# Seven block products in place of eight, on part of the gate and up projections of a float32 SwiGLU block

## The edit

In 10 of the 11 gate/up pairs of each feed-forward block, the first two chunks of gate and the first two of up (row chunks u = 0 and 1) are taken together. Per u that is a product of 2 by 2 blocks: two token blocks by two row blocks, times two row blocks by the two columns gate and up. It is computed from sums of blocks with seven block products of three matmuls each in place of eight. VectorE forms four sums of weight blocks per u (`weight_forms`), ScalarE and VectorE split them in high and low (`form_split`), and partial results are copied out of and added within PSUM (`seed`). The sums of activations are formed once per feed-forward block (`x_forms`). Consecutive pairs alternate between the PSUM bank sets A and J, and the multiplication of gate and up for one pair moves into the next. The hidden activations are kept unsplit in `H`, and are split while the first column block of down runs. The rings `raw`, `wh` and `wl` keep four buffers each.

```diff
-        silu_g = at("silu_g", 184, [P, T, NCOL])
-        hid = at("hid", 188, [P, T, NCOL])
+        H = at("H", 140, [P, DFF // P, S])
+        form_h = at("form_h", 96, [P, SU, 4, NCOL], F32R)
+        form_l = at("form_l", 112, [P, SU, 4, NCOL], F32R)
+        form = at("form", 128, [P, 4, NCOL])
+        xf_h = at("xf_h", 136, [P, SU, 4, P], F32R)
+        xf_l = at("xf_l", 188, [P, SU, 4, P], F32R)
+        xv = at("xv", 128, [P, SU, CK, S])
+        xf = at("xf", 132, [P, SU, 4, P])
+        hid = at("hid", 184, [P, T, NCOL])
...
+        def pair_order(f):
+
+            columns = sorted(("gate", "up"), key=lambda w: slot((w, f, 0)))
+            return [(w, k) for w in columns for k in range(SU)] + [(w, k) for w in ("gate", "up") for k in range(SU, CD)]
...
+                with sp.Fori(0, (NP - 1) // 2) as i:
+                    for o in range(2):
+                        chunk[0] = pair_chunk(f, o)
+                        col = bass.ds(i * (2 * NCOL) + (1 + o) * NCOL, NCOL)
+                        for which, k in pair_order(f):
+                            load(panel((w1 if which == "gate" else w3)[0], k, col), i, 2 * PAIR, top=(k == 0))
...
+                def product(bank, sh, sl, th, tl, begin, end):
+
+                    nc.tensor.matmul(bank, sl, th, start=begin, stop=False, skip_group_check=True)
+                    nc.tensor.matmul(bank, sh, th, start=False, stop=False, skip_group_check=True)
+                    return nc.tensor.matmul(bank, sh, tl, start=False, stop=end, skip_group_check=True)
+
+                def seven_products(i, o):
+
+                    c, per = pair_chunk(f, o), 2 * PAIR
+                    X = bank_set(o)
+                    t0, t1 = slice(0, P), slice(P, S)
+                    three = [(X[:, 1, 1], 1, 2), (X[:, 1, 0], 0, 0), (X[:, 0, 1], 2, 1)]
+                    for u in range(SU):
+                        r, k = (c + u) % RING, CK * u
+                        pe.wait_ge(high, lin(c + u + 1, i, per))
+                        pe.wait_ge(low, lin(c + u + 1, i, per))
+                        mm = product(X[:, 0, 0], uh[:, k, t0], ul[:, k, t0], wh[:, r, 0], wl[:, r, 0], u == 0, u == SU - 1)
+                        if u == SU - 1:
+                            mm.then_inc(products, 1)
+                        pe.wait_ge(form_high, lin(pair_count(f, o, 2 * SU, 2 * u + 2), i, 4 * SU))
+                        pe.wait_ge(form_low, lin(pair_count(f, o, 2 * SU, 2 * u + 2), i, 4 * SU))
+                        for bank, xs, ws in three:
+                            mm = product(bank, xf_h[:, u, xs], xf_l[:, u, xs], form_h[:, u, ws], form_l[:, u, ws], u == 0, u == SU - 1)
+                            if u == SU - 1:
+                                mm.then_inc(products, 1)
+                    pe.wait_ge(product_kept, lin(pair_count(f, o, 2, 1), i, 4))
+                    for u in range(SU):
+                        r, k = (c + u) % RING, CK * u + 1
+                        product(X[:, 0, 0], uh[:, k, t0], ul[:, k, t0], wh[:, r, 1], wl[:, r, 1], False, False).then_inc(used, 1)
+                    pe.wait_ge(seeded, lin(pair_count(f, o, 3, 2), i, 6))
+                    for u in range(SU):
+                        r = (c + SU + u) % RING
+                        pe.wait_ge(high, lin(c + SU + u + 1, i, per))
+                        pe.wait_ge(low, lin(c + SU + u + 1, i, per))
+                        product(X[:, 1, 0], xf_h[:, u, 3], xf_l[:, u, 3], wh[:, r, 1], wl[:, r, 1], False, False).then_inc(used, 1)
+                    pe.wait_ge(seeded, lin(pair_count(f, o, 3, 3), i, 6))
+                    for u in range(SU):
+                        k = CK * u + 1
+                        product(X[:, 0, 1], uh[:, k, t1], ul[:, k, t1], form_h[:, u, 3], form_l[:, u, 3], False, False)
...
+                def formed_pair(i, o):
+
+                    seven_products(i, o)
+                    for n, which in enumerate(("gate", "up")):
+                        chunk[0] = pair_chunk(f, o) + 2 * SU + n * (CD - SU)
+                        token_chunks((which, f, 0), uh, ul, range(SU, CD), CD - 1, i, 2 * PAIR, banks=bank_set(o)[:, slot((which, f, 0))])
...
+                def split_wait(k):
+                    if k < (NP - 1) * M // CK:
+                        pe.wait_ge(down_high, f * (NP - 1) * M // CK + k + 1)
+                        pe.wait_ge(down_low, f * (NP - 1) * M // CK + k + 1)
...
                 pair()
-                with pe.Fori(1, NP) as j:
-                    pair(j)
-
-                pe.wait_ge(hid_low, turned_before(f + 1))
+                pe.wait_ge(x_form_high, f + 1)
+                pe.wait_ge(x_form_low, f + 1)
+                with pe.Fori(0, (NP - 1) // 2) as i:
+                    for o in range(2):
+                        formed_pair(i, o)
...
+                def keep_hidden(i, o):
+
+                    act.wait_ge(hid_loaded, lin(256 * pair_count(f, o, 1, 1), i, 512))
                     for t in range(T):
-                        a = nc.scalar.activation(in_blocks(hidh[:, bass.ds(i * M, M), t * P:(t + 1) * P]), hraw_blocks(t), ACT.Copy)
-                    a.then_inc(hid_high, 1)
+                        a = nc.scalar.activation(in_blocks(H[:, bass.ds(i * (2 * M) + o * M, M), t * P:(t + 1) * P]), hraw_blocks(t), ACT.Copy)
+                    a.then_inc(hid_kept, 1)
...
+                def down_split(n):
+
+                    act.wait_ge(hid_kept, kept_count(f, n * CK // M + 1))
+                    nc.scalar.activation(hidh[:, n * CK:(n + 1) * CK], H[:, n * CK:(n + 1) * CK], ACT.Copy).then_inc(down_high, 1)
...
+                def form_split(u, h, i, o):
+
+                    act.wait_ge(formed, lin(pair_count(f, o, 3 * SU, 3 * u + (1, 3)[h]), i, 6 * SU))
+                    nc.scalar.activation(form_h[:, u, 2 * h:2 * h + 2], form[:, 2 * h:2 * h + 2], ACT.Copy).then_inc(form_high, 1)
...
+                def formed_pair(i, o):
+                    c, per = pair_chunk(f, o), 2 * PAIR
+                    X = bank_set(o)
+                    form_split(0, 0, i, o)
+                    form_split(0, 1, i, o)
+                    split(c, i, per)
+                    split(c + 1, i, per)
+                    form_split(1, 0, i, o)
+                    form_split(1, 1, i, o)
+                    for u in range(SU):
+                        split(c + SU + u, i, per, slice(1, CK))
+                    act.wait_ge(form_low, lin(pair_count(f, o, 2 * SU, 2 * SU), i, 4 * SU))
+                    act.wait_ge(products, lin(pair_count(f, o, 4, 1), i, 8))
+                    nc.scalar.activation(form[:, 0], X[:, 0, 0], ACT.Copy).then_inc(product_kept, 1)
+                    act.wait_ge(products, lin(pair_count(f, o, 4, 3), i, 8))
+                    nc.scalar.activation(form[:, 1], X[:, 1, 0], ACT.Copy).then_inc(product_kept, 1)
+                    for n in range(2 * SU, GATE_END + AHEAD + 1):
+                        split(c + n, i, per)
+                    act.wait_ge(used, lin(c + GATE_END, i, per))
+                    act.wait_ge(turned_ready, lin(pair_count(f, o, 1, 1), i, 2))
+                    silu(X[:, slot(gate)])
+                    for n in range(GATE_END + AHEAD + 1, PAIR):
+                        split(c + n, i, per)
+                    keep_hidden(i, o)
...
+                def down_split(n):
+
+                    dve.wait_ge(down_high, f * (NP - 1) * M // CK + n + 1)
+                    sl = slice(n * CK, (n + 1) * CK)
+                    nc.vector.tensor_tensor(hidl[:, sl], H[:, sl], hidh[:, sl].bitcast(F32), ALU.subtract).then_inc(down_low, 1)
+
+                def weight_forms(u, i, o):
+
+                    c, per = pair_chunk(f, o), 2 * PAIR
+                    g, v = (c + u) % RING, (c + SU + u) % RING
+                    for n, r in ((u, g), (SU + u, v)):
...
+                    step_of(nc.vector.tensor_tensor(form[:, 0:2], raw[:, v], raw[:, g:v + 1:SU, 0] if g < v else raw[:, g::-SU, 0], ALU.subtract), 1)
+                    step_of(nc.vector.tensor_tensor(form[:, 2], raw[:, v, 1], form[:, 0], ALU.subtract), 2)
+                    step_of(nc.vector.tensor_tensor(form[:, 3], raw[:, g, 1], form[:, 2], ALU.subtract), 3)
...
+                def form_split(u, h, i, o):
+
+                    dve.wait_ge(form_high, lin(pair_count(f, o, 2 * SU, 2 * u + h + 1), i, 4 * SU))
+                    sl = slice(2 * h, 2 * h + 2)
+                    nc.vector.tensor_tensor(form_l[:, u, sl], form[:, sl], form_h[:, u, sl].bitcast(F32), ALU.subtract).then_inc(form_low, 1)
...
+                def seed(i, o):
+
+                    X = bank_set(o)
+                    middle = X[:].rearrange("p s t n -> p (s t) n")[:, 1:3]
+                    dve.wait_ge(products, lin(pair_count(f, o, 4, 2), i, 8))
+                    dve.wait_ge(product_kept, lin(pair_count(f, o, 2, 1), i, 4))
+                    dve.wait_ge(form_low, lin(pair_count(f, o, 2 * SU, 2 * SU), i, 4 * SU))
```

(204 more changed lines are left out.)

31 lines of the change are left out of this document (7 added, 24 removed).

## The computation

```python
D_MODEL, SEQ, D_FF = 2048, 256, 5632

def swiglu(u, w1, w3, w2):
    return (jax.nn.silu(u @ w1) * (u @ w3)) @ w2

def reference(...):
    f = swiglu(rms_norm(h, ffn1_pre_g), ffn1_w1, ffn1_w3, ffn1_w2)
    h = h + 0.5 * rms_norm(f, ffn1_post_g)
    # then pooling mixer + SSD mixer, and cross-attention: not touched by the change
    ...
    f = swiglu(rms_norm(h, ffn2_pre_g), ffn2_w1, ffn2_w3, ffn2_w2)
    return h + 0.5 * rms_norm(f, ffn2_post_g)
```

## The kernel as it stood

| | |
|---|---|
| median of 3 runs | 2698.1 us (2697.16 to 2698.51) |
| profiled execution, its span | 2696.0 us |
| TensorE (PE) busy | 2686.7 us, 100% of the span |
| VectorE (DVE) busy | 1625.4 us, 60% |
| ScalarE (ACT) busy | 1301.4 us, 48% |
| chain of waits that ended last | PE 99%, DVE 1% |
| mean granted TensorE clock | 1.000 |
| the 16 DMA engines, 120 to 522 us | busy share 0.68 to 0.71, 203 to 205 GB/s |

### Profiler output for the unedited kernel

One profiled execution on the slowest core, in us unless ns is written; L12 is line 12 of the kernel. 1 busy time (PEld: TensorE's weight loads), 2 busy tenths in 40 slices (PEclk: granted clock), 3 DMA queues, 4 the chain that ended last, 5 costly groups with the idle time before them and its releaser, 6 DMA issues.

```text
span 2696.0 us, 35440 instructions
## 1 busy us (share of the span) xinstructions
PE 2686.7 (100%) x12324; PEld 2237.9 (83%) x12324; DVE 1625.4 (60%) x1899; ACT 1301.4 (48%) x1484; POOL 433.7 (16%) x771
## 2 busy tenths in 40 slices
PE   9999999999999999999999999999999999999998
PEld 8888888888888888888888888888888888888887
DVE  5555555544577555878888865566565555554444
ACT  5444444444455444455565653455654444444443
POOL 1121212000011100132332301232101212120000
PEclk9999999999999999999999999999999999999999
DMA  7676767666676776777677676777557767676664
GB/s 246 203 210 199 208 201 209 197 198 198 175 199 205 214 218 189 201 205 230 201 214 226 198 208 203 209 237 218 177 182 208 207 202 209 202 209 197 198 196 159
DMA packets 324265, 550.24 MB, mean 204 GB/s; under 512 B 62576, under 2 KB 63472, under 8 KB 323920
## 3 DMA queue, kind: packets, MB, share of 16 engines
q1 hardware_dynamic: 263520, 504.00, 62.4%
q0 software_dynamic: 27840, 41.06, 5.6%
q10 hardware_dynamic: 32816, 4.01, 1.0%
HBM read 519.53 MB, written 2.16 MB: 194 GB/s over the span
## 4 chain that ended last, share of the span: by engine, by line
PE 99%; DVE 1%; ACT 0%; ACTq 0%; issue 0%; DVEq 0%
PE J L716 31%; PE J L717 30%; PE J L722 30%; PE J L797 1%; PE J L754 1%; PE J L757 1%; PE J L756 1%; PE A L1026 1%; PE A L1025 1%; PE J L769 0%; PE A L811 0%; PE J L734 0%; PE J L736 0%; PE J L735 0%; PE A L831 0%; PE A L1036 0%
## 5 line engine op out<-in xcount | busy, mean ns | idle before, releaser
L1655 DVE TENSOR_TENSOR wl<-raw,wh 128x1024 fp32r<-128x1024 f32 x950 | 1155.3, 1222 | 935.3 <-ACT wh L1178 927.3
L1178 ACT ACTIVATE wh<-raw 128x1024 fp32r<-128x1024 f32 x950 | 1002.5, 1060 | 1225.9 <-PE J L722 1120.3
L716 PE MATMUL J<-wh,ul 128*128 128x512 f32 x2512 | 979.9, 390 | 0.0
L717 PE MATMUL J<-wh,uh 128*128 128x512 f32 x2512 | 977.5, 389 | 0.0
L722 PE MATMUL J<-wl,uh 128*128 128x512 f32 x2512 | 671.5, 389 | 0.0
L722 PEld LDWEIGHTS J<-wl,uh 128*128 128x128 f32 x2512 | 471.5, 188 | 98.1
L716 PEld LDWEIGHTS J<-wh,ul 128*128 128x128 f32 x2512 | 471.7, 188 | 97.5
L717 PEld LDWEIGHTS J<-wh,uh 128*128 128x128 f32 x2512 | 471.5, 188 | 97.0
L576 POOL DMA_DIRECT2D hraw<-turned x320 | 173.2, 550 | 734.4 <-DVE turned L1842 727.9
L716 PE MATMUL J<-wh,hidl 128*128 128x512 f32 x680 | 264.7, 389 | 0.0
L717 PE MATMUL J<-wh,hidh 128*128 128x512 f32 x680 | 264.5, 389 | 0.0
(11 more groups left out here) (303 smaller groups left out, 1918.9 us busy)
## 6 DMA issues: line engine op xcount, KB each, us to landing
raw<-in_ffn_w_dram SPq DMA_DIRECT2D x528, 512.0 KB, 4.4
raw<-in_w_in_dram SPq DMA_DIRECT2D x257, 512.0 KB, 4.2
raw<-in_w_ssd_out_dram SPq DMA_DIRECT2D x64, 512.0 KB, 4.2
raw<-in_w_pool_out_dram SPq DMA_DIRECT2D x32, 512.0 KB, 4.2
raw<-in_w_mix_out_dram SPq DMA_DIRECT2D x32, 512.0 KB, 5.9
hraw<-turned POOLq DMA_DIRECT2D x320, 32.0 KB, 4.0
csb<-cs_dram POOLq DMA_DIRECT2D x16, 512.0 KB, 7.5
raw<-in_pool_w_dram SPq DMA_DIRECT2D x8, 512.0 KB, 4.6
```

What stands on the lines that cost most here:

```text
L716: nc.tensor.matmul(o[:, t], b, wh[:, r, kk], start=(k == 0 and kk == 0), stop=False)
L717: nc.tensor.matmul(o[:, t], a, wh[:, r, kk], start=False, stop=False)
L1178: nc.scalar.activation(wh[:, r], raw[:, r], ACT.Copy).then_inc(high, 1)
L1655: nc.vector.tensor_tensor(wl[:, r], raw[:, r], wh[:, r].bitcast(F32), ALU.subtract).then_inc(low, 1)
```

## On the chip

The kernel now needs 1.8% more time.

The changed kernel takes 2747.2 us (median of 4 runs, 2744.7 to 2748.9), against 2697.8 us before: a ratio of 1.0179, 95% interval 1.0166 to 1.0191. It is 49 us slower. The profiled execution has a span of 2745.8 us, against 2696.0.

What follows compares the result with a forecast made beforehand. TensorE was taken to bound the feed-forward blocks; per pair, 9.5 us of matmuls plus 3.6 us of waits against 10.9 before, 2.2 us longer, made 45 us over twenty pairs: 2743 us, range 2715 to 2768.

Steps and rivals of the forecast that it cites:

- The main cause: Ahead of each pair, VectorE's serial job outlasts the lead the rings of four allow; TensorE idles about 3 us.
- The saving: In the feed-forward blocks, 6 of 192 matmuls fewer in each of 20 pairs: 27 us, 1.0%, all on the path.
- The start of the chain: VectorE's first sums need chunk c+2, c being the pair's first; its load lands about 4.2 us after TensorE starts c-4.
- The length of the chain: VectorE's passes and splits take about 6.6 us for each u; low sums ready 17.3 us after TensorE starts c-4.
- losses per pair: TensorE's waits in each pair: about 3 us for sums plus about 0.5 for the addition within PSUM, 3.6 us together.
- The moved work: Splitting of the hidden activations moves into down, where it should fit into idle time of ScalarE and VectorE.
- The strongest way to the other side: Sums start earlier or overlap far better, waits nearly hidden: about 2674 us; faster was given 0.12.

## Review

### Why the prediction was right, and where two of its terms were off

The forecast was 2743 us, between 2715 and 2768, and slower; measured are 2747.2 us, against 2697.8 before.

**The main cause**, as forecast: VectorE's serial work on the sums of weight blocks is longer than the lead that the rings of four chunks allow, and TensorE waits for it in every pair. With the sums left out and the seven products kept, the kernel took 2685.0 us in place of 2747.2: the sums cost 62 us, of which 10 to 12 are the clock that falls behind the waits, and the rest the waits themselves. With the sums on half as many chunks VectorE finished 2.1 us before TensorE needed them, no wait was left for them, and the time was 2708.9 us. That deeper rings would take the waits away too is only argued: no run changed the rings or moved the load.

**The saving.** Six matmuls fewer in each of 20 pairs, at 0.227 us, were to give 27 us. The count fell by 120. It is there, within the 3 us or so by which the times of one kernel vary: without sums the kernel is 13.2 us faster than before, and the wait for the addition in PSUM takes 20 x 0.57 = 11 us, which together are 25.

**The start of the chain.** The first sums were to wait for the load of the pair's third chunk and start 4.2 us after TensorE starts the chunk four before the pair. In the pair whose first matmul starts at 197.31 us, that moment lies 48 matmuls earlier, at 197.31 - 10.88 = 186.43; VectorE started at 190.35, 3.9 us after it, released by that load. In the first pair of each block the load came later, which the forecast did not have: TensorE waited 2.4 and 2.7 us ahead of the pair's first matmul, 5 us in all.

**The length of the chain: too long by 0.7 us.** It was priced at 6.6 us for each of two sets of sums, ready 17.3 us after that moment. Measured are 6.2 and 6.3 us (190.35 to 196.57 to 202.86), ready after 16.4, of which 0.3 us are the earlier start. Passes that don't wait for one another start 1.14 us apart, not 1.23 (194.30, 195.43 and 196.57 in the trace), and gaps in front of passes that do were 0.03 to 0.12 us. So TensorE lost about 2.5 us per pair for sums and splits, where 3.1 were forecast, and 0.5 for the addition in PSUM, as forecast (0.57 where no fall of the clock shortens it).

**The term that was missing: the clock.** The forecast said nothing of it; before the change it was 1.000. With the waits it fell to its lower level, 1.2 GHz, in 9 of 20 pairs, for 3.4 us each time, and matmuls started 0.43 us apart in place of 0.227. That slows them by 1.6 us a time, 14 us in all, or 0.7 us per pair. With idle time at these places filled by matmuls whose result is not used, it did not fall, and the kernel was 9.8 us faster (12.3 in the profiled spans). It is not 14, because in two of the nine pairs TensorE would have waited for VectorE anyway (the pair took 45.67 us with the fall and 45.68 without), and behind some others it waited less for the addition in PSUM.

The two errors cancel, and that is luck. Forecast were 3.6 us of losses per pair; measured are 2.5 + 0.5 + 0.7 = 3.7. So the total is closer than its terms deserve: against 2737.4 us, the time with the waits filled and no fall, the same forecast is about 6 us too high.

**The moved work**, which was to fit into idle time, does: with the eight ordinary products back and all else of the change kept, the kernel took 2699.4 us against 2698.2 before.

**The strongest way to the other side**, sums that start earlier or overlap better so that the time is 2674 us, did not come about, and even its best case is not in reach in this form: with no sums at all it is 2685.0 us, since TensorE still waits 0.57 us in each pair for the addition in PSUM, which has only 6 matmuls (1.36 us) to hide behind.

### What to carry to other kernels

To trade matmuls for sums on another engine, lay out the start and the end of that engine's whole serial chain, from the last load that it needs to the moment at which TensorE asks for the result; a mean busy share (60% before, 67% after) says nothing about it, and a ring bounds the lead however idle the engine is otherwise. Here half the chain fits and the whole one does not. Price what a short wait does to TensorE's clock beside the wait itself: here it added about 10 us to the 50 of the waits themselves. And an intermediate result that leaves PSUM and comes back needs independent matmuls behind which it can hide; with 6 of them it cost 0.57 us, with 3 about 1.1 (43.95 us for a pair of 189 matmuls, which at 0.2267 are 42.85).

### What was unexpected of the hardware

The granted clock fell although TensorE never stood still for long: in seven of the nine pairs there were only two waits, 0.6 to 1.2 and 1.6 us by the spacing of starts, within 4 us; in the other two, one of 2.4 and 2.7 us. Where the only wait in a pair was the one for the addition in PSUM, of 0.57 us, or of 1.1 us with sums on half as many chunks, it fell in no pair. And it did not follow from their lengths. The pair with idle times of 0.40 and 1.34 us (at 245.75 and 248.02) was followed by a fall, the one with 0.95 and 1.34 us (at 155.56 and 157.83) by none (L954 is the first matmul of each of the seven products; in brackets the idle time before it, and what ended it):

```profile
155.56 0.47 PE L954 MATMUL A<-wh,ul 128*128 128x512 f32 x1 [0.95 <-DVE wl L1801]
157.83 0.47 PE L954 MATMUL A<-form_h,xf_l 128*128 128x512 f32 x1 [1.34 <-DVE form_l L2060]
...
245.75 0.47 PE L954 MATMUL A<-wh,ul 128*128 128x512 f32 x1 [0.40 <-DVE wl L1801]
248.02 0.52 PE L954 MATMUL A<-form_h,xf_l 128*128 128x512 f32 x1 [1.34 <-DVE form_l L2060]
```

What decides between such pairs is open. The runs show only that the falls come with the waits, and go with them.
